# Five places in each mLSTM head for the modulation tiles, and none at the end of the last head

## The diff under test

Tile A of a head stays behind the broadcasts and transposes. The second tile moves from behind `ml_sum` to between S and kv, the third stays behind `ml_sum`, a fourth is put between the prompt's outputs and the samples' outputs, and what is left comes at the end of the head as before. The heads have 6, 6, 6, 5, 5 and 4 tiles (before: 5, 5, 5, 5, 6 and 6), so two, two, two, one, one and none come at the end (before: two in heads 0 to 3, three in heads 4 and 5). VectorE's `modulation_late` calls move with the tiles that complete each group of eight. ScalarE's list uses the same table `ADA_AT`: the copy of the first tile comes ahead of the exponential, the copies of all others behind the root for the head before.

```diff
-        ADA_AT = (0, 5, 10, 15, 20, 26, 32)
+        ADA_AT = (0, 6, 12, 18, 23, 28, 32)
...
                 ins.then_inc(ml_arg, 1)
+                if h == 4:
+                    modulation_late(2).then_inc(mod1_made, 1)
                 if h:
                     ml_mean(h - 1)
-                if h == 3:
-                    modulation_late(1).then_inc(mod1_made, 1)
+                if h == 1:
+                    modulation_late(0).then_inc(mod1_made, 1)
...
                 ins.then_inc(ml_head, 1)
-                if h in (1, 4):
-                    modulation_late((0, 2)[h // 4]).then_inc(mod1_made, 1)
+                if h == 2:
+                    modulation_late(1).then_inc(mod1_made, 1)
...
                 mm(bank(7, 448, TS, TS), k_[:, TP:T], q_[:, TP:T], start=True, stop=True).then_inc(ml_s, 1)
+                ada_tile(ADA_AT[h] + 1)
                 pe.wait_ge(ml_floor, h + 1)
...
                     ml_sum(h - 1)
-                ada_tile(ADA_AT[h] + 1)
                 ada_tile(ADA_AT[h] + 2)
...
                         if n:
                             mm(out, st(n - 1), m_qw[:, lo:lo + P], start=False, stop=True)
+                ada_tile(ADA_AT[h] + 3)
                 for pair, vv, st in ((0, mvT[0:TS, 4, v], lambda b: m_Cs[:, h % 2, b, 0:P]),
...
                 ins.then_inc(ml_kvs, 1)
-                for u in range(ADA_AT[h] + 3, ADA_AT[h + 1]):
+                for u in range(ADA_AT[h] + 4, ADA_AT[h + 1]):
                     ada_tile(u)
             ada_tile(32)
```

## The computation

```python
mod = jax.nn.silu(c.astype(jnp.float32)) @ w_ada + b_ada        # w_ada: 2048 x 12288
sh1, sc1, g1, sh2, sc2, g2 = jnp.split(mod, 6, axis=-1)
h = _rms(x, norm_gain[0]) * (1.0 + sc1[:, None]) + sh1[:, None]
z = h @ w_in
...
# mLSTM, 6 heads of 128, per chunk
s = jnp.einsum('bhik,bhjk->bhij', qc, kc) * jnp.exp(d_log - m_t[..., None])
num = w_inter[..., None] * jnp.einsum('bhck,bhkv->bhcv', qc, c_st) + jnp.einsum('bhij,bhjv->bhiv', s, vc)
den = w_inter * jnp.einsum('bhck,bhk->bhc', qc, n_st) + jnp.sum(s, axis=-1)
h = num / jnp.maximum(jnp.abs(den), jnp.exp(-m_t))[..., None]
c_new = decay[..., None, None] * c_st + jnp.einsum('bhc,bhck,bhcv->bhkv', w_k, kc, vc)
...
mix = jnp.concatenate([o_gla, o_ml, o_s5], axis=-1) @ w_out
x = x + (g1[:, None] * mix).astype(x.dtype)
```

## Baseline

| | before |
|---|---|
| median of 3 runs | 4856.35 us |
| the profiled execution's own time | 4890.59 us |
| span of the profiled execution | 4888.9 us |
| TensorE busy | 4531.7 us (93%) |
| VectorE busy | 2484.0 us (51%) |
| ScalarE busy | 1042.0 us (21%) |
| L1819, modulation tiles, all 48 | 138.5 us busy, 523 ns a matmul, 52.7 us idle before them, 49.9 of it for the loads |
| L2130, states of the samples in the heads | 37.1 us busy |
| L2123, outputs of the samples in the heads | 27.7 us busy |
| loads of w_ada | 48 x 2048 KB, 8.8 us from issue to landing |

### Profiler output for the unedited kernel

How to read it: one execution, slowest core, us unless ns; L and a number is a source line. 1 busy time by engine, 2 the same in 40 slices (tenths; PEclk the granted TensorE clock), 3 DMA queues, 4 the chain that set the end, 5 groups by cost and what they waited for, 6 DMA issues and landing times.

```text
span 4888.9 us, 69698 instructions
## 1 busy us (share of the span) xinstructions
PE 4531.7 (93%) x29892; PEld 4188.8 (86%) x29892; DVE 2484.0 (51%) x3708; ACT 1042.0 (21%) x1191; POOL 630.4 (13%) x492
## 2 busy tenths in 40 slices
PE   6799999999888899999999999999987998889898
PEld 3577777776688899999999999999976998889897
DVE  0488222214433426667667511111135987888785
ACT  1000101202121211222244421211222222222222
POOL 1000000001100000000000000000054884333330
PEclk8899999997799999999999999999988999999999
DMA  7211211137633122233334433333346999999993
GB/s 312 79 52 52 75 53 66 52 119 279 241 127 108 61 77 89 100 100 111 100 129 163 157 105 104 110 100 109 107 153 236 343 362 338 337 344 333 341 326 142
DMA packets 211415, 805.63 MB, mean 165 GB/s; under 512 B 35736, under 2 KB 101720, under 8 KB 155400
## 3 DMA queue, kind: packets, MB, share of 16 engines
q1 hardware_dynamic: 153992, 526.99, 30.9%
q0 software_dynamic: 37056, 212.73, 11.8%
q10 hardware_dynamic: 20160, 62.92, 3.2%
HBM read 724.74 MB, written 77.84 MB: 164 GB/s over the span
## 4 chain that ended last, share of the span: by engine, by line
PE 82%; DMA 8%; POOL 3%; DVE 3%; issue 3%; ACT 0%; SPq 0%; DVEq 0%; ACTq 0%
PE PS L2176 13%; PE PS L2178 13%; PE PS L2177 13%; PE PS L2047 11%; PE PS L2255 5%; PE PS L2256 5%; PE PS L2257 5%; PE PS L2050 4%; DMA arena<-in_peer_v 4%; DMA arena<-in_w_ada 3%; POOL attw L688 2%; PE PS L1819 2%; PE PS L2229 2%; PE PS L2155 1%; PE PS L2156 1%
## 5 line engine op out<-in xcount | busy, mean ns | idle before, releaser
L2176 PE MATMUL PS<-h_hi,blk_hi 128*128 128x288 f32 x4608 | 1371.8, 298 | 56.9 <-DVE h_lo L1566 32.0
L2178 PE MATMUL PS<-h_hi,blk_lo 128*128 128x288 f32 x4608 | 1361.7, 296 | 0.0
L2177 PE MATMUL PS<-h_lo,blk_hi 128*128 128x288 f32 x4608 | 1361.6, 295 | 0.0
L2176 PEld LDWEIGHTS PS<-h_hi,blk_hi 128*128 128x128 f32 x4608 | 868.9, 189 | 49.5 <-issue 30.3
L2177 PEld LDWEIGHTS PS<-h_lo,blk_hi 128*128 128x128 f32 x4608 | 869.2, 189 | 9.9 <-issue 9.9
L2178 PEld LDWEIGHTS PS<-h_hi,blk_lo 128*128 128x128 f32 x4608 | 868.6, 188 | 0.0
L2255 PE MATMUL PS<-co_hi,ev_hi 128*128 128x384 f32 x2048 | 699.1, 341 | 123.2 <-DVE arena L1726 101.8
L1572 DVE TENSOR_TENSOR blk_lo<-arena,blk_hi 128x2048 fp32r<-128x2048 f32 x144 | 330.0, 2291 | 829.3 <-ACT blk_hi L970 828.8
L2256 PE MATMUL PS<-co_lo,ev_hi 128*128 128x384 f32 x2048 | 696.6, 340 | 19.6 <-issue 19.6
L2257 PE MATMUL PS<-co_hi,ev_lo 128*128 128x384 f32 x2048 | 696.0, 340 | 17.9 <-issue 17.9
L2047 PE MATMUL PS<-arena 128*128 128x288 f32 x2176 | 551.6, 414 | 2.2 <-ACT arena L771 2.2
(11 more groups left out here) (441 smaller groups left out, 4518.8 us busy)
## 6 DMA issues: line engine op xcount, KB each, us to landing
arena<-in_peer_ut SPq DMA_DIRECT2D x128, 1024.0 KB, 5.3
arena<-in_peer_v SPq DMA_DIRECT2D x256, 512.0 KB
arena<-in_w_ada SPq DMA_DIRECT2D x48, 2048.0 KB, 8.8
activation_scratch<-arena ACTq DMA_DIRECT2D x128, 288.0 KB, 5.4
arena<-in_w_f SPq DMA_DIRECT2D x17, 2048.0 KB, 7.7
gate_scratch<-arena ACTq DMA_DIRECT2D x12, 2048.0 KB, 7.2
arena<-activation_scratch SPq DMA_DIRECT2D x32, 768.0 KB
arena<-gate_scratch SPq DMA_DIRECT2D x32, 768.0 KB
```

Of the source, the lines that this page charges most:

```text
L2176: mm(split(k)[:, x], hi[:, c], h_part[0][:, c, cols], start=c == 0, stop=False)
L2177: mm(split(k)[:, x], hi[:, c], h_part[1][:, c, cols], start=False, stop=False)
L2178: ins = mm(split(k)[:, x], lo[:, c], h_part[0][:, c, cols], start=False, stop=c == KC - 1)
```

## A guess before measuring

TensorE was taken to bound the mLSTM heads. The terms -16 + 3 - 9 - 4 + 9 gave -17 us; 1 us off for the early second tile left 16 us less: 4840 us, range 4825 to 4853.

## Timing with the edit

New time over old: 0.9972, so close to no change.

The kernel with the change takes 4845.4 us (median of 20 runs, 4832.03 to 4854.86) against 4857.23 us before (median of 20 runs, 4838.69 to 4869.03). The ratio is 0.9972 with a 95% interval of 0.9963 to 0.9982: faster by 0.28%, that is 9 to 18 us (11.8 us between the two medians).

A forecast was written before the change was run, and what follows sets the result against it.

The forecast's parts named there:

- What bounds the heads: In the mLSTM heads: TensorE bounds them, with sizeable waits of only 16.8 and 11.8 us, so a moved tile costs its time.
- The end of a head is the dear place, the middle the cheap one: A tile takes 3.64 us at a head's end, 1.93 us in the middle; with turn and wait, the middle costs about 3.0 us.
- The sum by heads: Last head -16 + 3 us, head 4's third end tile -9, heads 3 and 4 -4, heads 0 to 2 +9: -17 us.
- The term that was mis-sized most: Second tile ahead of kv: its ScalarE copy waits behind the previous head's root, delaying the third tile; 1 us for all heads.
- The strongest counter-case of the prediction: Early second tile delays kv, third tile stalls 4 to 5 us in five heads, loads wait: about 4872 us; slower had 0.05.
- The tail: Behind the last head: without three tiles the sum of squares starts 16 us sooner, the tail follows; one middle tile costs 3.

## Looking back

### Why the prediction was right, and which of its terms were mis-sized

The main cause of the measured outcome (4857.2 to 4845.4 us, ratio 0.9972) is that the modulation tiles stand further apart, so that they come faster than their 2 MB loads less often. TensorE's waits for those loads fell from 16.8 us, the longest of 4.3 us, to 7.4 us, the longest of 2.8 us. When both kernels loaded only a quarter of each tile, so that there was nearly nothing to wait for, the stretch of the heads (from the first broadcast of head 0 to the sum of squares behind head 5; 288.8 us before, 279.8 us after) took 269.6 us in the old order and 268.6 us in the new one, and the kernels took 4832.5 and 4840.4 us: the gain was gone. That shows the cause for the change as a whole, each stretch from one execution. It isn't the only thing the change does: with quarter loads TensorE was still busy for 5.8 us less in the new order, which 5.0 us of longer waits for copies and ahead of the last sum of squares nearly cancelled. And with the second tile put back behind the sum of squares the kernel waited 15.8 us for loads, nearly as long as before, and the stretch was still 275.0 us, since TensorE was busy for 11.3 us less.

The forecast of 4840 us was 5.4 us too low. The measured 0.28% lies within 0.3%, which the prediction gave 0.42, and not over it, which it gave 0.53.

- **What bounds the heads.** The prediction said that TensorE bounds them, so that a moved tile costs its own time wherever it lands. That held: with the new numbers of tiles per head but the old places, the kernel was no faster (ratio 1.0013, 1.0000 to 1.0027), and the stretch of the heads grew from 288.8 to 293.8 us. A shorter tail behind the last head alone is thus not what pays; two of its three tiles were gone in that run, too.
- **The end of a head is the dear place, the middle the cheap one.** The prediction priced the third tile at an end at 9 us with its wait for a load, any other tile at an end at 3.64 us and its turn, and a tile between the outputs at 3 us. Adding that place alone brought the kernel to a ratio of 0.9983 (0.9974 to 0.9993) and the longest wait for a load from 4.3 to 2.1 us; the tile there took 1.93 us and its turn 0.51 us in all six heads of the changed kernel. The price of the other end tiles was misread, though: before, the second tile at the end of heads 1 to 4 took 1.93 us, so that moving it saves about 0.6 us in head 3 (its turn 0.61 us, its wait 0.51 us and 1.93 us, against 0.51 and 1.93 us) and not 2 us.
- **The sum by heads.** Heads 0 to 2 were to grow by 9 us and grew by 11.1 us (43.4, 43.9, 47.5 to 47.0, 47.9, 51.0 us). Head 3 was to shrink by 2 us and shrank by 2.5 us, but only about 0.6 us of that is the moved tile, so that this agreement is luck. Head 4 was to shrink by 11 us and shrank by 8.2 us. Head 5, with the tiles behind it gone, was to shrink by 13 us and shrank by 9.3 us. Together that is 9.0 us less in the profiled execution where 17 us had been summed up; heads 0 to 2 together, head 4 and head 5 each came out 2 to 4 us worse than forecast. The 20 runs put the kernel's gain at 9 to 18 us, which still holds the 16 us that were forecast.
- **The term that was mis-sized most** is the second tile of a head, moved ahead of the chunk states (kv), for which 1 us was taken off in all. ScalarE copies it only behind the square root for the head before; that root waits for a sum of squares which now comes later, and TensorE stood idle for 1.90 us ahead of the third tile, the one behind the sum of squares, in each of five heads, 9.5 us. Part of that only took the place of waits for the third tile's load. What wasn't in the sum at all is what comes next: in four of the five heads the third tile then took 2.66 to 3.64 us; before, it had taken 1.93 us in four of them. The strongest counter-case of the prediction, a stall of 4 to 5 us in each of these heads and about 4872 us for the kernel, did not come. With ScalarE's copy of the second tile put ahead of the root, four of the five took 1.93 us again, TensorE's busy time in the stretch fell from 257.2 to 248.6 us, and the stretch from 279.8 to 269.9 us. In the kernel's time the two don't differ (ratio 0.9974, 0.9959 to 0.9989, against 0.9972 for the change as it is), so this gain is seen in the stretch of one execution only, and whether the kernel keeps any of it stays open.
- **The tail.** Counted from the start of its own head, the last sum of squares was to come 13 us sooner (16 us for the tiles gone, 3 us back for the one in the middle) and came 9.3 us sooner. The third tile of 2.66 us lies in that head, and with no tile at the end TensorE waits 2.2 us for VectorE's last state update and the square.

Two tiles at the end of head 4 before show what a tile costs at either level of the clock, without a wait for a load:

```profile
1274.61 3.64 PE L1819 MATMUL PS<-arena,silu 128*32 128x256 f32 x32
...
1279.77 1.93 PE L1819 MATMUL PS<-arena,silu 128*32 128x256 f32 x32 [0.40 <-DVE modT L1101]
```

In the first the granted clock was 0.50 of full speed, the lower of the two levels (1.2 and 2.4 GHz); TensorE had just done the narrow matmuls of the samples' states. So a tile at the end of a head can be dear for its clock, too, and not only for its wait. In the second it was 1.00. In the third tile at that end, behind 4.28 us for its load, the clock was 0.50 and the time 3.64 us again; in the third tile in the middle of the same head, behind a wait of 1.73 us, it was 1.00 and 1.93 us. The Trainium skill says in "TensorE: Matmul & The Clock Gate", section "HAM oscillation — how this bites in real kernels", that a wait for data can drop TensorE's clock, so that the next tile starts cold and the wait costs more than its own length. The tile behind the 4.28 us agrees with that; the one behind the 1.73 us shows that not every wait does it, and the one at 1274.61 us that the clock was low without a wait as well.

In the changed kernel the second tile of head 5 had ended at 1307.8 us, and its copy started at 1312.27 us, behind the root that started at 1311.67 us. The Trainium skill says in "TensorE: Matmul & The Clock Gate", section "Architectural detail: the array is 16× 32×32, not 1× 128×128", that ScalarE works strictly in order; these two rows agree.

### What to carry to other kernels

Work that waits for a ring of loads belongs where its distance to the next such work is at least the time of a load (8.8 us from issue to landing here); count what stands between two uses of one slot, not how many pieces a stage has. When a piece moves ahead on one engine, look at where its copy stands in the in-order list of the engine that empties it: here the copy behind the root turned an earlier tile into a wait of 1.90 us in five heads. A wait on TensorE should be priced with the chance that the work behind it runs at the lower clock as well. A gain read from the stretch of one execution should be looked for in the kernel's time, too: with the copy put ahead of the root the stretch of the heads was 9.9 us shorter than with the change as it is, and the kernel's ratio was 0.9974 against 0.9972.

### What the runs showed of the hardware

- A wait of 1.9 us on TensorE was followed by a third tile (32 matmuls) of 2.66 to 3.64 us in four of five heads, and of 3.21 to 3.52 us in four of five when only a quarter of each tile was loaded; with ScalarE's copy of the second tile ahead of the square root, behind waits of 0.56 to 1.02 us, it took 1.93 us in four of four. Where the tile was slow, that is 0.7 to 1.7 us on top of the wait. The length of the wait alone doesn't decide it: with the second tile back behind the sum of squares a third tile took 3.41 us behind 1.16 us (granted clock 0.54), and before one took 1.93 us behind 1.73 us (granted clock 1.00).
- The busy time of TensorE for the same 2006 matmul records in the heads lay between 248.6 and 267.5 us in the eight kernels with different orders of the tiles and sizes of the loads, with a mean granted clock of 0.77 and 0.73 of full speed. How much of that comes from the order of the tiles and how much differs from one execution to the next isn't shown. The gain of one execution's stretch need not be the kernel's: with only the place between the outputs added, it fell by 19.3 us, and the kernel by 3 to 13 us.
